# Memory queries projected last, convolution sums taken over two pages that GpSimd adds up, and other waits and steps moved

### What is the reference?

```python
z = jnp.einsum('bld,de->ble', h, w_in)
ca, cb, hq, hf, hi, hgate, mq, gl = jnp.split(z, idx, axis=-1)
u = ca * jax.nn.sigmoid(cb)                       # branch A: causal depthwise convolution, 31 wide
c = _causal_dwconv(jnp.concatenate([conv_prefix, u], axis=1), conv_w, conv_b)
c = jax.nn.silu(_layernorm(c, conv_ln_g, conv_ln_b))
p_conv = jnp.einsum('blc,cd->bld', c, w_conv_out)
o, new_hg = _hgrn2_chunkwise(q, k, v, logf, hg_state)   # branch B: gated recurrence, chunks of 32
o = _rmsnorm(o, hg_norm_g).reshape(B, L, D_HGRN) * jax.nn.silu(hgate)
s = jnp.einsum('blhd,bmhd->bhlm', qm, mem_k) * (MEM_HEAD_DIM ** -0.5)   # branch C: 256 memory tokens
om = jnp.einsum('bhlm,bmhd->blhd', jax.nn.softmax(s), mem_v)
merged = g[:, :, 0] * p_conv + g[:, :, 1] * p_hg + g[:, :, 2] * p_mem
x = x + _rmsnorm(merged @ w_out, norm_post_mix)
h = _rmsnorm(x, norm_pre_ffn)
x = x + _rmsnorm((silu(h @ w_gate) * (h @ w_up)) @ w_down, norm_post_ffn)
```

### Which lines change?

TensorE's mq projection moves from ahead of i to behind cb, ca and "ut". ScalarE's order follows it: v first, `ln_root` behind v of tile 1, `ln_silu` and `key_windows(3)` beside the mq reads. On VectorE the reciprocal of the layer norm becomes a step of its own (`ln_recip`) between `gated(0)` and `gated(1)`; all four `gated` come ahead of `windows_a` and `windows_b`, and the "ut" step stays behind the windows. GpSimd's queue loads the mq weights behind ca. GpSimd now adds the four squares to one page and the four convolution pages to another, and `ln_sums` reads one page each. In the tiles, `probs(2tt+1)` and `o_gate` go ahead of the S update. In the FFN the pages are turned by eight, so that the wait for `h2_out.at(3)` moves from j = 0 to j = 14. The sample group's own `ln_sums` is as before.

```diff
         def act3(j):
-            return rb(156 * KB + KB * j, 512)
+            return rb(156 * KB + KB * ((j + 8) % 22), 512)
...
                 if G.gi == 0:
                     norm_T("m0")
-                    pe.wait_ge(*w1_in["mq"].at(3))
                 else:
                     ln_sums(GROUPS[G.gi - 1])
-                for h in range(4):
-                    b = next_bank()
-                    mm(bank(b)[:, 0:Wg], feat("mq", h)).then_inc(*proj_done.up(G.name, "mq", h))
-                    held[b] = mq_ready.at(G.name, h)
...
                 if G.gi == 0:
+                    pe.wait_ge(*w1_in["mq"].at(3))
+                for h in range(4):
+                    b = next_bank()
+                    mm(bank(b)[:, 0:Wg], feat("mq", h)).then_inc(*proj_done.up(G.name, "mq", h))
+                    held[b] = mq_ready.at(G.name, h)
+                if G.gi == 0:
                     memory_kv()
...
-                take(4)
-                mm(bank(4)[:, 0:G.W], [(ones32[:], LF(G, j)) for j in range(4)])
-                take(5)
                 if G.kind == "p":
                     pe.wait_ge(*csq_ready.at(G.name))
-                mm(bank(5)[:, 0:G.W], [(ones32[:], LK(G, j)) for j in range(3 if G.kind == "p" else 4)]).then_inc(*sums_done.up(G.name))
+                take(4)
+                mm(bank(4)[:, 0:G.W], [(ones32[:], v) for v in ([LK(G, 1)] if G.kind == "p" else [LF(G, j) for j in range(4)])])
+                take(5)
+                mm(bank(5)[:, 0:G.W], [(ones32[:], v) for v in ([LK(G, 0)] if G.kind == "p" else [LK(G, j) for j in range(4)])]).then_inc(*sums_done.up(G.name))
...
                 decay(3)
+                gated(0)
+                if Pv:
+                    ln_recip(Pv)
+                gated(1)
                 if Pv:
                     ln_scale(Pv)
+                gated(2)
+                gated(3)
                 if G.kind == "p":
                     windows_a()
+                    windows_b()
                 else:
                     kends_s()
-                gated(0)
-                gated(1)
-                if G.kind == "p":
-                    windows_b()
-                gated(2)
-                gated(3)
...
+                    probs(2 * tt + 1)
+                    o_gate(G, tt)
                     dve.wait_ge(*kv_done.at(G.name, tt))
...
                     dve.tensor_copy(Sbf[:], S32[:]).then_inc(*S_ready.up(G.name, tt))
-                    probs(2 * tt + 1)
-                    o_gate(G, tt)
...
-                    if j == 0 and G.gi == 0:
+                    if j == 14 and G.gi == 0:
                         dve.wait_ge(*h2_out.at(3))
...
                 if J == 0:
+                    if G.gi:
+                        pool.wait_ge(*br_out[0].at(G.gi - 1))
+                    for c in range(2):
+                        pool.wait_ge(*conv_evac.at(G.name, c))
+                        step(pool.tensor_tensor(LK(G, c), LF(G, c), LF(G, c), op=ALU.mult), "sq", c)
                     pool.wait_ge(*pool_step.at(G.name, "sq", 1))
+                    step(pool.tensor_tensor(LK(G, 0), LK(G, 0), LK(G, 1), op=ALU.add), "ss", 1)
+                    pool.wait_ge(*pool_step.at(G.name, "ss", 1))
+                    step(pool.tensor_tensor(LK(G, 1), LF(G, 0), LF(G, 1), op=ALU.add), "sum", 1)
                 else:
+                    for c in (2, 3):
+                        pool.wait_ge(*conv_evac.at(G.name, c))
+                        step(pool.tensor_tensor(LK(G, 2), LF(G, c), LF(G, c), op=ALU.mult), "sq", c)
+                        pool.wait_ge(*pool_step.at(G.name, "sq", c))
+                        step(pool.tensor_tensor(LK(G, 0), LK(G, 0), LK(G, 2), op=ALU.add), "ss", c)
+                        pool.wait_ge(*pool_step.at(G.name, "ss", c))
+                    step(pool.tensor_tensor(LK(G, 2), LF(G, 2), LF(G, 3), op=ALU.add), "sum", 2)
+                    pool.wait_ge(*pool_step.at(G.name, "sum", 2))
+                    pool.tensor_tensor(LK(G, 1), LK(G, 1), LK(G, 2), op=ALU.add).then_inc(*csq_ready.up(G.name))
```

More of the change, by code:

```diff
@@ L978, in stage_proj @@
                     norm_evac("m0", memT[:, :, 0:128])
-                for h in range(4):
-                    act.wait_ge(*proj_done.at(G.name, "mq", h))
-                    if Pv and h == 0:
-                        act.wait_ge(*br_out[2].at(Pv.gi))
-                    act.copy(qT(G)[:, h, :], next_bank()[:, 0:Wg]).then_inc(*mq_ready.up(G.name, h))
-                    if Pv and h == 1:
+                for tt in range(len(G.tiles)):
+                    act.wait_ge(*proj_done.at(G.name, "v", tt))
+                    act.copy(vb(tt), next_bank()).then_inc(*v_ready.up(G.name, tt))
+                    if Pv and tt == min(1, len(G.tiles) - 1):
                         ln_root(Pv)
@@ L987, in stage_proj @@
                     norm_evac("m1", memT[:, :, 128:256])
-                for tt in range(len(G.tiles)):
-                    act.wait_ge(*proj_done.at(G.name, "v", tt))
-                    act.copy(vb(tt), next_bank()).then_inc(*v_ready.up(G.name, tt))
-                key_windows(0)
-                key_windows(1)
                 for j in range(4):
@@ L998, in stage_proj @@
                     next_bank()
-                    if Pv:
-                        ln_silu(Pv, j)
-                    if j < 2:
-                        key_windows(2 + j)
+                    if j:
+                        key_windows(j - 1)
                 if G.gi >= 3:
@@ L1009, in stage_proj @@
                     next_bank()
+                for h in range(4):
+                    act.wait_ge(*proj_done.at(G.name, "mq", h))
+                    if Pv and h == 0:
+                        act.wait_ge(*br_out[2].at(Pv.gi))
+                    act.copy(qT(G)[:, h, :], next_bank()[:, 0:Wg]).then_inc(*mq_ready.up(G.name, h))
+                    if h == 0:
+                        key_windows(3)
+                    if Pv:
+                        ln_silu(Pv, h)
                 if G.gi == 0:
@@ L1311, in ln_center, with ln_recip @@
                     dve.tensor_tensor(LF(G, j), LF(G, j), mean, op=ALU.subtract).then_inc(*own(G.name, "cen", j))
+            def ln_recip(G):
+                dve.wait_ge(*root_ready.at(G.name))
+                dve.reciprocal(ln_var(G), ln_var(G)).then_inc(*own(G.name, "rln"))
             def ln_scale(G):
                 var = ln_var(G)
-                dve.wait_ge(*root_ready.at(G.name))
-                dve.reciprocal(var, var).then_inc(*own(G.name, "rln"))
                 dve.wait_ge(*dve_step.at(G.name, "rln"))
@@ L1481, in stage_sample @@
                 ln_center(G)
+                ln_recip(G)
                 ln_scale(G)
@@ L1654, in gpsimd_program @@
             root(2, 1.0 / 1024, EPS)
-            weights(W("mq"), w1["mq"], w1_in["mq"])
             root(3, 1.0 / 1024, EPS)
@@ L1661, in gpsimd_program @@
             weights(W("ca"), w1["ca"], w1_in["ca"])
+            weights(W("mq"), w1["mq"], w1_in["mq"])
             weights(wmk, wkv[0], wkv_in, 0)
```

13 lines of the change are left out of this document (3 added, 10 removed).

### What did one profiled run look like?

The page is one execution under the profiler, slowest core; times in us unless marked ns, Lnnn a source line. Parts: engine busy times, 40 slices in busy tenths (PEclk is TensorE's granted clock), DMA queues, the critical chain, the costliest instruction groups (busy, mean ns, idle before and its releaser), DMA issues.

```text
span 1536.0 us, 23512 instructions; the slowest of 8 cores (1499.9 to 1536.0 us)
## 1 busy us (share of the span) xinstructions
PE 1282.6 (84%) x8260; PEld 642.7 (42%) x8260; DVE 653.5 (43%) x1017; ACT 513.0 (33%) x1087; POOL 214.9 (14%) x345
## 2 busy tenths in 40 slices
PE   2987787797797554449999899877999999999997
PEld 1444344344344333224444444443444444444445
DVE  5835756756756425124554555441122122212122
ACT  3546357356456335102232333241111101101111
POOL 6323213213223012000010110110000000000000
PEclk9997899898899776669999999999999999999999
DMA  9977927926916978950455522279111021020020
GB/s 210 176 127 116 150 42 115 158 39 111 152 43 86 150 215 279 317 190 1 124 125 139 148 83 72 92 228 359 56 69 42 1 98 40 1 110 28 1 89 29
DMA packets 47519, 176.98 MB, mean 115 GB/s; under 512 B 12251, under 2 KB 13275, under 8 KB 37405
## 3 DMA queue, kind: packets, MB, share of 16 engines
q1 hardware_dynamic: 37037, 128.80, 24.8%
q0 software_dynamic: 10368, 46.67, 22.7%
HBM read 182.86 MB, written 77.20 MB: 169 GB/s over the span
## 4 chain that ended last, share of the span: by engine, by line
PE 63%; DMA 17%; issue 6%; DVE 6%; ACT 4%; POOL 2%; SPq 1%; DVEq 0%; ACTq 0%; POOLq 0%
PE Q L477 49%; PE Q L872 11%; DMA br_d<-arena 9%; DMA h_d<-arena 2%; DMA arena<-w1ca 2%; DMA arena<-gains 2%; DVE S L1467 1%; DMA arena<-b_kt 1%; PE Q L602 1%; DVE stat L1439 1%; DVE arena L1430 1%; DMA x_d<-arena 1%; POOL arena L1647 1%; DVE arena L1451 1%; POOL stat L1622 1%
## 5 line engine op out<-in xcount | busy, mean ns | idle before, releaser
L477 PE MATMUL Q<-arena 128*128 128x512 bf16 (+3 forms) x5096 | 952.8, 348 | 155.4 <-ACT arena L983 40.8
L477 PEld LDWEIGHTS Q<-arena 128*128 128x128 bf16 x5096 | 462.3, 101 | 641.1 <-issue 209.6
L1609 DVE TENSOR_TENSOR arena<-arena,Q 128x512 bf16<-128x512 f32 (+1 forms) x110 | 66.6, 607 | 274.1 <-PE Q L477 263.0
L872 PE MATMUL Q<-arena 128*128 128x512 bf16 x748 | 162.3, 379 | 0.0
L1244 ACT ACTIVATE arena<-Q 128x512 f32<-128x512 f32 (+1 forms) x110 | 58.7, 533 | 293.7 <-PE Q L477 280.9
L1620 POOL TENSOR_SCALAR stat<-stat 128x1 f32<-128x1 f32 x70 | 18.8, 268 | 880.4 <-ACT arena L899 879.4
L1202 ACT ACTIVATE arena<-Q 128x512 f32<-128x512 f32 (+1 forms) x120 | 63.3, 533 | 200.7 <-PE Q L477 180.8
L1562 DVE SCALAR_TENSOR_TENSOR arena<-arena,Q 128x512 f32<-128x512 f32 (+1 forms) x120 | 70.8, 604 | 121.7 <-PE Q L477 64.5
L872 PEld LDWEIGHTS Q<-arena 128*128 128x128 bf16 x748 | 73.2, 98 | 88.0
L899 ACT ACTIVATE arena<-Q 128x1024 bf16<-128x1024 f32 x34 | 34.8, 1024 | 161.4 <-PE Q L872 119.0
L1591 DVE SCALAR_TENSOR_TENSOR arena<-Q,stat,gA 128x1024 f32<-128x1024 f32 x17 | 21.8, 1283 | 111.2 <-POOL stat L1622 111.2
(11 more groups left out here) (167 smaller groups left out, 1091.5 us busy)
## 6 DMA issues: line engine op xcount, KB each, us to landing
b_late<-w_late POOLq DMA_DIRECT2D x27, 1024.0 KB, 14.4
arena<-x_all SPq DMA_DIRECT2D x34, 512.0 KB, 5.1
arena<-b_late SPq DMA_DIRECT2D x10, 1024.0 KB, 15.1
arena<-b_late SPq DMA_DIRECT2D x8, 1152.0 KB, 14.8
x_d<-arena SPq DMA_DIRECT2D x17, 512.0 KB, 6.6
arena<-x_d SPq DMA_DIRECT2D x17, 512.0 KB, 3.2
y<-arena SPq DMA_DIRECT2D x17, 512.0 KB, 2.6
arena<-b_late SPq DMA_DIRECT2D x13, 512.0 KB, 15.1
```

What stands on the lines that cost most here:

```text
L477: ins = pe.matmul(out, lhsT=a, rhs=b, start=(start and i == 0), stop=(stop and i == n - 1))
L872: ins = pe.matmul(bank(b), lhsT=act3(j)[:, 128 * tt:128 * tt + 128], rhs=wfd[:, j, 512 * hf:512 * hf + 512], start=(j == 0), stop=(j == 21))
L1609: dve.tensor_tensor(act3(j)[:, 0:G.W], sg3(j % 2)[:, 0:G.W], bank(2 * (j % 2) + 1)[:, 0:G.W], op=ALU.mult).then_inc(*act_ready.up(G.name, j))
```

### What were the times without the change?

| | us |
|---|---|
| median of 3 runs | 1537.09 (1534.54 to 1542.28) |
| profiled execution | 1537.55 |
| span of its slowest core (3) | 1536.0 |
| spans of cores 0 to 7 | 1508.3, 1530.4, 1510.4, 1536.0, 1522.7, 1499.9, 1521.6, 1530.5 |
| TensorE busy (span of core 3) | 1282.6 (84%) |
| VectorE, ScalarE, GpSimd busy | 653.5, 513.0, 214.9 |
| chain that ended last | TensorE 63%, DMA 17%, issue 6%, VectorE 6%, ScalarE 4%, GpSimd 2% |

### What did the forecast say?

First phase bound by waits in the tiles, and in projections by TensorE's work plus one DMA wait. On core 3, 13.4 + 15.3 + 7.4 + 16 + 4 + 8.1 - 5.3 = 58.9 off 1537.5 gave 1478 us, range 1463 to 1503.

### Did it help?

The kernel now needs 3.0% less time.

The changed kernel ran in 1497 us (median of four executions; the profiled one 1492.75), against 1540 for the kernel before it in the same session: a ratio of 0.9701, 95% interval 0.9621 to 0.9780. Faster, inside the range of 1463 to 1503, and 19 us above the 1478 forecast. One of the four, with four cores slowed (1631.83 us), is left out of the ratio but not of the 1497; the median of the other three is 1492.75, 15 us above the forecast.

A forecast was written before the change was run, and what follows sets the result against it.

The forecast's parts named there:

- mq late: Projections of p1, p2, p3: TensorE's wait for the DMA goes; 13.4, 15.3 and 7.4 us less.
- rival (1): Transfers stay the bound: 7 us lost in each of three groups, nothing gained in s; 1503 us, chance 0.14.
- Sums: Layer norm sums over two pages for seven: 4.3 us saved a group, counted within the projection stages.
- rival (2): VectorE becomes the bound of the projection, 6 us late in p1 to p3: 1496 us, chance 0.11.
- State update: Tiles of p0 to p2: probabilities 1.55 us earlier in twelve tiles, 16 us less; p3 nothing in all.
- rival (3): The clock gives more, slow convolution taps in tiles of p0 to p2 return: 1471 or 1468 us, chance 0.12.
- GpSimd against VectorE: Tiles: GpSimd's added operations delay VectorE's norm and probabilities, 0.8 us a group, bounds 0 and 2.5.
- p0: p0's projection: mq no longer fills the wait for the m1 transposes; 5.3 us lost, bounds 3 to 7.
- Samples: Sample group: store wait goes but sconvT limits the gain to 5.3 us; 4 us less, bounds 0 and 8.
- FFN: FFN start: TensorE's wait for the store of p3's h2 goes; 8.1 us less, bounds 6 and 8.
- Rival (4): Slower: short waits in cb and ca keep TensorE's clock at the 1.2 GHz level; 1582 us, chance 0.03.
- Rival (5): Waits only move; gains before the sample group are lost there to the DMA queue: 1530 us, chance 0.02.

The follow-up runs named there:

- b_state: The kernel before the change with only the state update moved behind the gates: ratio 0.9977 to the kernel before.
- a_nostate: The changed kernel with the state update ahead of the gates again: ratio 0.9782 to the kernel before, where the changed kernel has 0.9701.
- a_copies: The changed kernel with two 1 MB copies behind p0's last tile put off to the end of p1's GpSimd steps: ratio 0.9662 to the kernel before.
- a_nosums: The changed kernel with the sums over seven f32 pages and GpSimd's five operations a group again: ratio 0.9657 to the kernel before.
- a_m1: The changed kernel with VectorE's norm of the second memory tile moved ahead of decay(2): ratio 0.9618 to the kernel before.
- a_sconv: The changed kernel with the load of sconvT issued behind the store of the samples' hT: ratio 0.9630 to the kernel before.
- b_ffn: The kernel before with only the FFN's buffers turned by eight and the h2 wait at the fifteenth product: ratio 0.9966 to the kernel before.

### Why was the prediction right, and where it wasn't?

**The bound and the main part.** Right: mq late alone gives 2.0%, its wait for the DMA was the largest thing to take. On core 3 p2 and p3 came within 1.5 us of their sums (53.5 for 54.3, 58.3 for 59.8), with the waits where they were put (the third v 2.3 us for 1.2, the gates 0.2 to 0.3 each for 0.6, "ut" 1.2 for 2). 1.7 us of each came from the clock and not from the sum: f and q took 13.97 us for 15.66 and 15.65, where the sum left them as they were.

**p1.** Wrong by 6.8 us: "the wait goes, by a margin of 2 us on ScalarE and near 7 on TensorE" took the store's landing of 188.3 from the old trace, 37 us behind its issue. The landing isn't a property of the store; the copies that share its engines set it. Shorter tiles and a later p0 left them less time (the first copy of p0's tiles was issued 9.2 us later on core 3, the store only 2.8), and it came at 204.4, 50.5 us behind its issue. Against rival (1) stood that "such a share doesn't grow with the backlog"; b_state and a_nostate show that the store takes longer with shorter tiles, a_copies that the copies are the cause. Rival (1) was right in p1 on core 3 (7 us, its price per group), and wrong in p2 and p3 there. Why the store took 41 to 42 us on cores 0 and 2 and 50 to 51 on cores 1, 3 and 5 of one execution, issued within 2 us of each other, is open.

**Sums.** "In the new order they count": wrong by about 3 us of 4.3 a group. The stages of p2 and p3 came out right because the waits for v and the gates were in them; but these waits exist only because the sums are short, and the long sums would have had none. This is rival (2) in small: VectorE's chain sets the projection's pace, and TensorE meets it early.

**State update.** Right in size (15.2 for 16 on core 3; 12 by a_nostate), and in part by luck. The 16 were to be idle time of TensorE alone, "it passes on all of it". The idle time in the tiles of p0 to p2 fell by 8.1 us only: the wait for the probabilities gave 14.6 (24.6 to 10.0), and other short waits took 6.5 of it back. The other 9.4 us came from the clock, which this term had at nothing and rival (3) had at 7. p3's tiles lost 2.3 where nothing was expected. And the prediction didn't say that the part pays only with mq late.

**GpSimd against VectorE.** 0.8 us a group was taken. VectorE's probabilities took 334/350/823 ns (least, median, most) after and 333/350/826 before; over 500 ns took 3 of the 64 after, 5 before and none in a_nosums, whose longest took 356. So what the added operations cost the probabilities is 1.4 us in all on core 3 (23.9 us for 22.4 in a_nosums). The rule of the Trainium skill (SBUF — State Buffer, section "SBUF: two separate sides") would have given 2.5 us a group: a_nosums has five GpSimd operations fewer and 1.0 us more of TensorE's a group, so by the rule its groups would have been 1.5 us shorter than the changed kernel's. From p1 to p2, p2 to p3 and p3 to s (medians of the differences) they lasted 104.0, 100.1 and 94.7 us for 101.7, 97.8 and 94.8, the last without a wait for mq on any core of either kernel: the trace doesn't show the rule's price.

**p0.** 9.2 lost for 5.3, above the bound of 7: the m1 transposes came at 60.8 (59.5 expected), and behind 8.7 us of idle time the clock was granted 0.68 from 60 to 70 us, 2.2 us on the block. a_m1 shows that the gap wasn't needed.

**Samples.** 2.1 for 4, and by medians nothing (166.7 for 165.8 us from s to the gates): the 14.7 us wait went and one of 13.1 for sconvT came. That was the bound the prediction named, and a_sconv shows it.

**FFN.** 10.0 us on core 3 for 8.1: the wait, and 1.9 us that the sum didn't have, most of it the slow output behind the wait (3.50 us, 1.73 at full pace). By the median of the cores it is 8.1 (505.7 to 497.6), since core 3's wait was a long one; b_ffn alone shows 5 us in the kernel's time.

**The other cores.** This step failed: "by the same steps they close up without passing core 3". Core 3 was the slowest in the profiled execution before because it had much of what differs from core to core: 40.8 us of mq waits (core 1 had 41.3, core 7 43.7), and 863.4 us from the gates to the end where the median was 854.1. The second phase gave it 8.6 us that the change doesn't touch (355.8 to 347.2 us, the medians 348.5 and 347.6). It isn't a slow core: in fourteen executions of the kernel before in another session it spanned 1507 to 1537 us, and seven different cores were the slowest. A sum made on the slowest core takes its bad luck for the kernel's. The median span went from 1522.2 to 1480.0, 42 us, and the slowest core after is one with bad luck of its own: core 6 waited 13.1 us for sconvT and had a slow clock in p0 and p1, about 14 us (p1's sums at 180.7, on cores 0 to 5 at 165.4 to 167.3). Its cause is below and open.

That the two totals for core 3 agree (58.9 and 58.3) is luck: p1 fell short by 6.8 us, p0 by 3.9 and the samples by 1.9, and 8.6 us of the second phase and the clock of f, q and the tiles, which were not in the sum, made up for them.

**Clock.** Rival (3) was right on core 3, on top of the forecast and not in place of it: all twelve tiles of p0 to p2 run at 1.00, their five taps took 1.27 or 1.28 us each, where seven had been slow, and f and q took 13.97 us in each group for 15.65 to 16.24. Rival (4) didn't come: behind the wait of 2.32 us in p2 three outputs took 5.34 us, full pace. In p1 the block behind the same wait was 1.8 us slow (0.83 granted from 180 to 190 us), far from the low level throughout. Rival (5) held at one place, sconvT.

### What carries over to other kernels?

A DMA's latency in a trace is that of the traffic of that moment. If a change makes the stage ahead of it shorter, the latency can grow by what was saved and by more (b_state, core 3: issued 3.5 us earlier, landed 11.6 later) until something moves the traffic; so before costing such a change, list what shares the engines with the transfer and when, also what another queue issues behind it. Cost a change on a median core as well as on the slowest, and add up only what both have. Parts that each give nothing alone (0.9977, 0.9993) can be worth 12 us (the state update) or still nothing (the sums) in company; test a part by taking it out of the whole.

### What the chip showed that wasn't expected

Granted clock of core 6 and of core 3 in the changed kernel, in four stretches of TensorE (busy, clock, DMA share, GB/s):

```profile
60.00:70.00 10.00, 7.38 (x32) 0.68 1.04 156
150.00:160.00 10.00, 8.78 (x126) 0.81 0.96 123
210.00:220.00 10.00, 9.91 (x39) 0.81 0.33 54
240.00:250.00 10.00, 7.66 (x122) 1.00 0.56 157
```

```profile
60.00:70.00 10.00, 9.20 (x36) 0.68 1.06 166
150.00:160.00 10.00, 8.61 (x53) 1.00 0.96 134
210.00:220.00 10.00, 7.54 (x72) 1.00 0.13 53
240.00:250.00 10.00, 7.26 (x119) 1.00 0.73 80
```

Both were at 0.68 behind the gap in p0. Core 3 came back to 1.00, core 6 and its neighbour 7 went to 0.81 and stayed there up to 230 us, TensorE busy all the time; the f32 sums took 2.27 us for 1.88. The same was seen on cores 4 and 5 in a_m1, and on no core in the other twelve kernels profiled. The value lies between the two levels (1.2 and 2.4 GHz). What starts it is open; in a_m1 core 4's clock fell below 1.00 between 40 and 50 us, before its gap ahead of m1, so that gap isn't needed for it. The other two executions of the changed kernel that count don't have it on core 6 (mean granted clock 0.940 and 0.941, for 0.930).

Also unexpected: the load of sconvT needs 7 or 39 us by 30 us of issue time, and late, it delays four cores (1, 3, 5, 6) by 9 us while the other four aren't touched.
